# PEER expert stage of a two-layer backbone: 448 tokens dense and 192 gathered slots instead of 384 and 256

### What is the reference?

```python
def peer_ffn(h, wq, sub_keys, u_tab, v_tab):          # h: 640 tokens x 1024
    q = (x @ wq).reshape(n, PEER_HEADS, 2, PEER_DQ // 2)      # 8 heads, 2 x 128
    s = jnp.einsum('nhcd,hckd->nhck', q, sub_keys)            # 128 keys a side
    s1, i1 = lax.top_k(s[:, :, 0], 16); s2, i2 = lax.top_k(s[:, :, 1], 16)
    cand = s1[..., :, None] + s2[..., None, :]                # 256 candidates
    top, pos = lax.top_k(cand, 16)
    idx = i1 * 128 + i2 at pos                                # 128 rows of 16384 a token
    gate = softmax(top)
    act = gelu(einsum('nd,nhkd->nhk', x, u_tab[idx]))
    return einsum('nhk,nhkd->nd', gate * act, v_tab[idx])
```

### What was edited?

Gathered rows go to one and a half token tiles. The half tile's 64 tokens lie on 128 partitions, half of their slots each, so there are 192 gathers a table instead of 256, 12 in a turn instead of 16, from a ring of 6. 448 tokens are dense: the first products have 448 columns instead of 384, the gates stage has 14 tiles instead of 12, and the selection makes 50 blocks ahead instead of 52. The dense half tile is multiplied by v without a split, in plain fp32, its two halves of 512 columns on two 64-column groups of TensorE in one bank. The output sums now take seven banks, and both first products of a turn go to the eighth, one ahead of each of the first two output blocks. v has four buffers, each loaded again when its output block is done. The fold adds the two halves of the half tile's sums.

```diff
 AHEAD = 64
-PER_TILE = 11
-IN_SELECT = 52
-SPARSE = 2
-ND = NT - SPARSE * P
-ORDER = [*range(TILES - SPARSE, TILES), *range(TILES - SPARSE)]
+PER_TILE = 10
+IN_SELECT = 50
+HALF = P // 2
+FULL = 3
+ND = FULL * P + HALF
+ORDER = [4, 3, 0, 1, 2]
+OWN = (P, HALF)
...
         for kc in chunks:
-            mm = split3(pe, self.g.ps[:, slot, 0:ND], [x[:, slot, kc, :] for x in self.u2],
+            mm = split3(pe, self.g.ps[:, self.banks[slot], 0:ND], [x[:, slot, kc, :] for x in self.u2],
                         [x[:, kc, 0:ND] for x in self.g.h2], start=(kc == 0), stop=(kc == KC - 1))
         return mm
 
     def hidden(self, pe, n, slot, first=False):
         pe.wait_ge(self.u_lo, n + 1)
         if not first:
-            pe.wait_ge(self.h_taken, n - 1)
+            pe.wait_ge(self.h_taken, n - 1 if self.banks[0] != self.banks[1] else n)
         self.products(pe, slot, range(KC)).then_inc(self.h_ready, 1)
...
-    def row_numbers(self, ve, k, x, first, second, base):
-
-        k.then(ve.scalar_tensor_tensor(self.act[x][:, :], first, float(NKEY), second, ALU.mult, ALU.add))
-        k.did(ve.tensor_scalar(self.rows[x][:, :], self.act[x][:, :], base, None, ALU.add))
+        self.rows = [g.sb(st, "rows", [P, n], U32) for n in OWN]
+        self.share = [g.sb(st, "share", [P, n]) for n in OWN]
+        self.act = [g.sb(st, "act", [P, n]) for n in OWN]
+
+    def places(self, x):
+
+        if x == 0:
+            return [(slice(0, P), slice(0, P), 0)]
+        return [(slice(h * HALF, (h + 1) * HALF), slice(HALF, P), h) for h in range(2)]
+
+    def take_slots(self, ve, k, x, first, second, weight, each, base):
+
+        k.then(ve.scalar_tensor_tensor(self.act[0][:, :], first, float(NKEY), second, ALU.mult, ALU.add))
+        n = OWN[x]
+        for to, tokens, h in self.places(x):
+            slots = slice(h * n, (h + 1) * n)
+            heads = slice(h * n // TOPK, (h + 1) * n // TOPK)
+            k.did(ve.tensor_scalar(self.rows[x][to, :], self.act[0][tokens, slots], base[tokens], None, ALU.add))
+            k.did(ve.tensor_tensor(self.share[x][to, :].rearrange("p (h k) -> p h k", k=TOPK), weight[tokens, heads, :],
+                                   each[tokens, heads].unsqueeze(2).broadcast_to([tokens.stop - tokens.start, n // TOPK, TOPK]), ALU.mult))
+        k.wait()
 
...
@@ -1848,9 +1862,15 @@
             turns(sync, tile)
 
 
-RING = 8
-PER_TURN = 16
-DOT_TURNS = P // PER_TURN
+RING = 6
+PER_TURN = 12
+DOT_TURNS = (P + HALF) // PER_TURN
+
+
+def own_row(i, q):
+
+    x = int(q % 3 == 2)
+    return x, i * (4 if x else 8) + (q // 3 if x else q - q // 3)
 
...
             stores_done(pool)
             tables = d["peer_u_rows"], d["peer_v"].rearrange("l i (j d) -> (l i j) d", d=D)
-            m = 0
-            for table in tables:
-                for x in range(SPARSE):
-                    for slot in range(P):
-                        if m >= RING:
-                            pool.wait_ge(used, m - RING + 1)
-                        rows = bass.IndirectOffsetOnAxis(own.rows[x][:, slot:slot + 1], 0)
-                        pool.indirect_dma_start(ring[:, m % RING, :], None, table, rows).then_inc(row_in[m % RING], 16)
-                        m += 1
+            for m in range(2 * DOT_TURNS * PER_TURN):
+                if m >= RING:
+                    pool.wait_ge(used, m - RING + 1)
+                i, q = divmod(m, PER_TURN)
+                x, slot = own_row(i % DOT_TURNS, q)
+                rows = bass.IndirectOffsetOnAxis(own.rows[x][:, slot:slot + 1], 0)
+                pool.indirect_dma_start(ring[:, m % RING, :], None, tables[i // DOT_TURNS], rows).then_inc(row_in[m % RING], 16)
 
...
-            def turn(i, spilled, more):
-                for j in (2, 3):
-                    sync.wait_ge(v_lo, i * GB + (j - 1))
-                    load_v(i, j)
-                if spilled:
-                    for b in range(2):
-                        sync.wait_ge(w_lo, i * GB + (b + 1))
-                        load_spilled(i + 1, b)
-                    for j in (2, 3):
-                        sync.wait_ge(v_lo, i * GB + (j + 1))
-                        load_v(i + 1, j - 2)
+            def turn(i, more, loads):
+                def used_up(j):
+                    sync.wait_ge(added, i * GB + (GB + j + 1))
+
+                if more:
+                    used_up(0)
+                    load_v(i + 1, 0)
+                    load_spilled(i + 1, 0)
                     sync.wait_ge(weighed, i * GB + GB)
                     load_gates(i + 1)
-                if more:
+                    used_up(1)
+                    load_v(i + 1, 1)
+                    load_spilled(i + 1, 1)
+                if loads:
                     for b in range(2):
                         hid.load(sync, i * 2 + (AHEAD + 4 + b), b)
+                if more:
+                    for j in (2, 3):
+                        used_up(j)
...
             def tokens_first():
 
-                for x in range(SPARSE):
-                    for kc in range(KC):
-                        for j, h in enumerate(g.h2):
-                            mm = pe.matmul(g.flat[:, 1024 * (x + 1) + kc * P:1024 * (x + 1) + (kc + 1) * P],
-                                           h[:, kc, ND + x * P:ND + (x + 1) * P].bitcast(F32), g.ident, start=(j == 0), stop=(j == 1))
+                for x, at in enumerate(own_at):
+                    for to, tokens, _ in own.places(x):
+                        cols = slice(ND, NT - P) if x else slice(NT - P, NT)
+                        for kc in range(KC):
+                            for j, h in enumerate(g.h2):
+                                mm = pe.matmul(g.flat[to, at + kc * P:at + (kc + 1) * P], h[:, kc, cols].bitcast(F32), g.ident,
+                                               start=(j == 0), stop=(j == 1), skip_group_check=True)
                     mm.then_inc(turned_h, 1)
 
             def output(i, j, first=False, last=False):
 
                 pe.wait_ge(v_lo, i * GB + (j + 1))
                 pe.wait_ge(w_lo, i * GB + (j + 1))
-                for n in range(YN):
+                for n in range(2 * FULL):
                     t, half = divmod(n, 2)
-                    mm = split3(pe, g.ps[:, Y0 + n, :], [x[:, j, t * P:(t + 1) * P] for x in w2],
-                                [x[:, j, half * 512:(half + 1) * 512] for x in v2], start=first, stop=last)
+                    split3(pe, g.ps[:, Y0 + n, :], [x[:, j, t * P:(t + 1) * P] for x in w2],
+                           [x[:, j, half * 512:(half + 1) * 512] for x in v2], start=first, stop=last)
+                for half in range(2):
+                    mm = pe.matmul(g.ps[half * HALF:(half + 1) * HALF, Y0 + 2 * FULL, :], (ha if j < 2 else hh)[:, j % 2, FULL * P:ND],
+                                   v[:, j, half * 512:(half + 1) * 512], start=first, stop=last, skip_group_check=True)
                 mm.then_inc(added, 1)
 
             def turn(i, first=False, last=False):
-                for b in range(2):
-                    hid.hidden(pe, i * 2 + (AHEAD + b), b)
                 for j in range(GB):
+                    if j < 2:
+                        hid.hidden(pe, i * 2 + (AHEAD + j), j)
                     output(i, j, first and j == 0, last and j == GB - 1)
...
                 v_low(i, 2)
-                rows(0, 1)
+                rows(0, 1, 2)
                 weigh(i, 2)
-                rows(2)
+                rows(3)
                 w_low(i, 2)
                 v_low(i, 3)
-                rows(3)
+                rows(4, 5)
                 weigh(i, 3)
-                rows(4)
+                rows(6)
                 w_low(i, 3)
-                rows(5)
                 if not last:
                     hid.u_low(ve, i * 2 + (AHEAD + 2), 0)
-                rows(6)
+                rows(7)
                 if not last:
                     hid.u_low(ve, i * 2 + (AHEAD + 3), 1)
-                rows(7, 8)
+                rows(8)
                 if not last:
                     v_low(i + 1, 0)
-                rows(9, 10)
-                if not last:
                     v_low(i + 1, 1)
-                rows(11, 12)
+                rows(9, 10, 11)
                 if not last:
                     weigh(i + 1, 0)
-                rows(13)
-                if not last:
                     weigh(i + 1, 1)
                     w_low(i + 1, 0)
-                rows(14)
-                if not last:
                     w_low(i + 1, 1)
-                rows(15)
-
-            def weights_of(x):
-                ve.wait_ge(acted, x + 1)
-                ve.tensor_tensor(own.act[x][:, :], own.act[x][:, :], own.share[x][:, :], ALU.mult).then_inc(shared, 1)
 
             stores_done(ve)
...
             with ve.Fori(0, DOT_TURNS) as i:
-                turn(i, False, dot(0))
-            with ve.Fori(DOT_TURNS, 2 * DOT_TURNS) as i:
-                turn(i, False, dot(1))
-            for x in range(SPARSE):
```

(144 more changed lines are left out.)

13 lines of the change are left out of this document (7 added, 6 removed).

### What does the profiler show before the change?

The page is one execution under the profiler, slowest core; times in us unless marked ns, Lnnn a source line. Parts: engine busy times, 40 slices in busy tenths (PEclk is TensorE's granted clock), DMA queues, the critical chain, the costliest instruction groups (busy, mean ns, idle before and its releaser), DMA issues. The chain is left out here.

```text
span 5157.1 us, 78818 instructions
## 1 busy us (share of the span) xinstructions
PE 4192.3 (81%) x29134; PEld 3640.1 (71%) x29134; DVE 3765.5 (73%) x6707; ACT 1603.1 (31%) x2322; POOL 1497.4 (29%) x1046
## 2 busy tenths in 40 slices
PE   6975996888788888888778579869887788888886
PEld 4944775888777777777668257759876777777775
DVE  2245664369997999999932567533999799999997
ACT  3133542323242222222231435232333322222223
POOL 0000000000005777777600000000000076777774
PEclk8986987999998999999989779789999999999998
DMA  5140001223379999999921400011334799999996
GB/s 195 61 158 12 2 2 35 78 82 124 106 224 362 408 409 409 406 409 409 361 67 49 154 4 2 2 69 49 116 122 144 244 401 409 409 403 409 409 409 249
DMA packets 398567, 1079.12 MB, mean 209 GB/s; under 512 B 37248, under 2 KB 176768, under 8 KB 394752
## 3 DMA queue, kind: packets, MB, share of 16 engines
q1 hardware_dynamic: 250880, 539.10, 29.2%
q0 software_dynamic: 147456, 536.94, 26.3%
HBM read 996.47 MB, written 79.43 MB: 209 GB/s over the span
## 5 line engine op out<-in xcount | busy, mean ns | idle before, releaser
L1912 POOL DMA_INDIRECT ring<-peer_u_rows,rows x512 | 732.1, 1430 | 2756.7 <-issue 1333.4
L196 PE MATMUL ps<-vhi,wlo 128*128 128x512 f32 x1536 | 655.5, 427 | 276.0 <-DVE wlo L2056 275.4
L1912 POOL DMA_INDIRECT ring<-peer_v,rows x512 | 743.1, 1451 | 252.0 <-DVE acc L2074 166.1
L196 PE MATMUL ps<-hhi,ulo 128*128 128x384 f32 x2048 | 713.4, 348 | 102.1 <-DVE ulo L1473 97.8
L198 PE MATMUL ps<-hhi,uhi 128*128 128x384 f32 x2048 | 701.7, 343 | 0.0
L197 PE MATMUL ps<-hlo,uhi 128*128 128x384 f32 x2048 | 701.4, 342 | 0.0
L2074 DVE SCALAR_TENSOR_TENSOR acc<-ring,act,acc 128x1024 f32<-128x1024 f32 x512 | 660.1, 1289 | 23.1 <-DMA ring<-peer_v,rows 3.4
L2065 DVE SCALAR_TENSOR_TENSOR ring<-ring,acc 128x1024 f32<-128x1024 f32 x512 | 620.2, 1222 | 55.7 <-DMA ring<-peer_u_rows,rows 48.6
L197 PE MATMUL ps<-vlo,whi 128*128 128x512 f32 x1536 | 644.5, 420 | 0.0
L198 PE MATMUL ps<-vhi,whi 128*128 128x512 f32 x1536 | 640.8, 417 | 0.0
L196 PEld LDWEIGHTS ps<-vhi,wlo 128*128 128x128 f32 x1536 | 317.4, 207 | 369.5 <-issue 292.0
(11 more groups left out here) (333 smaller groups left out, 7844.2 us busy)
## 6 DMA issues: line engine op xcount, KB each, us to landing
u<-peer_u SPq DMA_DIRECT2D x256, 512.0 KB
v<-peer_v SPq DMA_DIRECT2D x256, 512.0 KB
gates<-stage SPq DMA_DIRECT2D x24, 2048.0 KB, 9.6
gw<-gates SPq DMA_DIRECT2D x64, 768.0 KB
mod_ring<-mod_late SPq DMA_DIRECT2D x16, 2048.0 KB, 8.8
hidden<-hh SPq DMA_DIRECT2D x128, 192.0 KB, 1.9
ha<-hidden SPq DMA_DIRECT2D x128, 192.0 KB
proj_raw<-w_proj SPq DMA_DIRECT2D x42, 512.0 KB, 3.6
```

The lines of the kernel that those rows point to most:

```text
L196: pe.matmul(out, lhs[1], rhs[0], start=start, stop=False)
L1912: pool.indirect_dma_start(ring[:, m % RING, :], None, table, rows).then_inc(row_in[m % RING], 16)
```

### How fast was the old version?

| what | value |
|---|---|
| median of 3 runs | 5168.91 us |
| the profiled execution | 5158.91 us, span 5157.1 us |
| busy: TensorE, its weight loads, VectorE, ScalarE, GpSimd | 81%, 71%, 73%, 31%, 29% |
| gathered rows, u: VectorE line 2065, 512 operations | mean 1222 ns |
| gathered rows, v: VectorE line 2074, 512 operations | mean 1289 ns |
| software DMA queue (the gathers) | 536.94 MB |
| hardware DMA queue (all else) | 539.10 MB |

### Faster or slower?

Run time went up by 0.94%.

The changed kernel takes 5215.88 us (median of 4 runs, 5202.12 to 5224.3) against 5167.24 us before (4 runs, 5161.39 to 5170.03): a ratio of 1.0094, 95% interval 1.0079 to 1.0108: slower, clear of the scatter, but by less than 2%. The profiled execution is the fastest of the four, 5202.12 us.

A forecast was written before the change was run, and what follows sets the result against it. DMA held the experts stage before; TensorE was to bound it afterwards. Gates cost 25 us a layer, experts saved 11, selection and fold added 1: 15 us a layer, 30 in both, giving 5198 us, between 5140 and 5260.

The forecast's parts named there:

- the limit of before: Experts stage before the change: DMA holds it at 406 GB/s, 31.0 us a turn, with VectorE close behind at 29.2.
- Direction: Whole kernel against the one before: slower 0.57, same 0.15, faster 0.28.
- Gates: Gates stage: two more tiles at 12.6 us each cost 25 us a layer.
- Selection: Selection stage, taken together with the fold: the two about even out, 1 us added.
- The fp32 pairs: TensorE in the experts stage: four pairs added to each turn at nearly 1 us each, 4 us.
- The other terms: TensorE's turn in the experts stage: 48 first products at about 0.205 us, 9.8 us; 72 split products, 16.3 us.
- the 11 us saving of this stage: Experts stage: turns of 30.6 us, 980 us a layer instead of 991, so 11 us a layer saved.
- TensorE as the only limit: Experts stage after the change: DMA (26.4 us a turn) and VectorE no longer bound it; TensorE does, at 30.1 us.
- That allowance: Experts stage: little slack in the chain through the reload of v, so 30.6 us a turn expected instead of 30.1.
- The other side: Experts stage: pairs under 0.9 us and TensorE without waits, 29.6 us a turn, time near 5131 us; faster 0.28.

### Why was the prediction right in its direction and time, and where its sum was wrong?

**The main cause.** The kernel became slower (ratio 1.0094) because the two further tiles of the gates stage cost 26.9 us a layer, and the experts stage, which had a quarter fewer gathered rows and should have paid for them, did not get shorter: 12 to 16 us longer a layer, as the turns of its second half took 32.2 us instead of 31.2 on average. There the change took away the limit of before (DMA: with 12 rows in a turn from a ring of 6 and nothing else changed, the old kernel took 4847.64 us instead of 5165.53, 26.0 us a turn) and put two others in its place, both at about 31 us a turn. One is TensorE's own work, 30.97 us. The other is a loop: a block of v is reloaded only when its output block is done, lands 7 to 8.7 us later, and VectorE waits for the second block 3.7 to 5.5 us in each turn before it can make the weights of the next turn's first output block. Each was shown by taking away the other: with half of the gathered rows left out the loop shrank and every turn stood at TensorE's 30.97 us (5169.53 us in all); with the half tile's fp32 products left out TensorE had 26 us of work at the full clock and the turn was still 31.1 (5217.87 us); with those products out and all loads of v moved ahead it fell to 26.4 to 27.0 us (4912.33 us), DMA full at 409 GB/s.

**Direction, time and the limit of before: right.** Forecast were 5198 us in a range of 5140 to 5260, and slower as the likeliest; measured 5215.88. That DMA held the experts stage before fits the old kernel with 12 gathered rows in a turn, whose 26.0 us are close to the 25.7 that bytes over rate give, at 409 GB/s in both; as fewer rows also took 4.4 us a turn off VectorE, that run alone does not part the two. The total came out near the forecast partly by luck: over both layers the experts stage was 49 us worse than forecast (27 us lost instead of 22 gained), and selection, fold and the start of layer 2 together 24 us better. And whoever counts a difference under 2% as the same finds a chance of only 0.15 for it in the forecast.

**Gates: right.** 12.6 us a tile were read from the stores, 25 us a layer for two tiles; the stage grew by 26.9. No run changes this stage alone; it is read from the two traces.

**Selection: mis-sized.** It was put down as even, with 1 us for selection and fold together. It became 12.5 and 15.8 us shorter. A tile of it takes 60.8 us instead of 64.8, from one copy of scores to the next: one block fewer is made ahead in each of the full tiles, so VectorE has one split of 1.2 us less, and its waits for ScalarE's high parts fell from 19.8 to 10.4 us over the stage in layer 1. That this is all of it was not tested.

**The fp32 pairs: mis-sized.** A pair is the two plain fp32 products of the dense half tile behind each output block. Nearly 1 us a pair was taken from an early stage, where sixteen records took 3.64 us, 0.91 for each round of four overlapping products; a pair costs 1.24 us. The row was misread twice. Sixteen records there are eight products, since each plain fp32 product stands in the trace as two, so a round took 1.82 us and not 0.91. And TensorE was granted half of its clock there: the same eight products took 1.92 us, 0.96 a round, where the clock was full (timeline, then busy times by stretch):

```profile
39.43 1.92 PE L340 MATMUL ps<-mod_ring,scond 128*32 128x512 f32 x16 [0.31 <-DMA mod_ring<-mod_early]
...
39.43:41.35 1.92, 1.92 (x17) 0.48 (x17) 0.00 (x0) 0.00 (x0) 0.00 (x0) 1.00 0.58 222
51.29:54.93 3.64, 3.64 (x18) 0.66 (x17) 0.00 (x0) 0.18 (x1) 0.00 (x0) 0.50 1.02 439
```

The two errors cancel by luck, and the price of a pair behind another pair came out right: made twice in a row, the second pair cost 0.94 us. What was not counted is the way from the split products to the pair and back, 0.30 us each time. The other terms held: first products of 448 columns 0.202 us against 0.205, split products 16.3 us. TensorE's own turn is 30.97 us where 30.1 was forecast, 28 us a layer more, and with it the 11 us saving of this stage became a loss.

The Trainium skill says in "TensorEngine Tiling (Array Packing)", Key Properties, that a change of tiling mode drains TensorE. The trace agrees: the pair that stands between full-width products costs 0.30 us more than one behind another pair. The number format changes there as well, and no run parts the two.

**TensorE as the only limit: wrong.** The forecast said that after the change TensorE alone bounds the stage, and allowed 0.5 us a turn for the loop through the reload of v. That allowance was about right in size, 0.7 us on average; what failed is that TensorE's work alone was thought to set the turn, since the loop is nearly as long and stays when that work shrinks. In the turn of the first half that was followed step by step the loop is 30.6 us, 0.4 below TensorE's work. In the second half it is above it: the three gathered rows that VectorE uses in it take 4.06 us up to the weights instead of 3.43, their starts 1.42 us apart instead of 1.14 (by the code, a row of v there also waits for the sum that the one before it left). There TensorE waits 0.8 us in the median turn, and turns are 32.2 us long on average.

**The other side was priced wrong.** Cheaper pairs, with no waits of TensorE, were to make the kernel faster, near 5131 us. With no pairs at all the time was 5217.87 us, as the loop stays, and TensorE, which then waits longer, was granted a lower clock: after a wait of 2.64 us the next 4.15 us had a granted clock of 0.59, for most of them the level of 1.2 instead of 2.4 GHz, with matmul starts 0.43 us apart instead of 0.23. In the changed kernel, with waits of about 0.8 us a turn, the granted clock stayed at 1.00.

The Trainium skill says in "DMA: Bandwidth & Descriptors", Issuing engines are not separate DMA queues, that transfers from SyncE and GpSimd run on the same 16 engines and interleave. The trace agrees: a 512 KB block of v lands after a median of 7.1 us in the changed kernel and after 5.0 with half of the gathers left out. That, beside the rows that VectorE uses within the loop, is how gathered rows, which cost TensorE nothing, still lengthened it.

### What carries over to other kernels?

An engine that is busy for 299 of 300 us, with 0.9 us of waits, proves one limit, not the only one: before its work is cut, look at how long before its need the next operand is ready (here 0.4 us), since a loop with so little slack takes the whole gain. When a buffer gets a second, later reader, such as a plain fp32 product beside a split, its reload moves behind that reader, and the landing time of the load enters the turn. Work that is moved from a full resource to one with slack pays only up to the next limit: add up each engine's turn and each loop afterwards, with prices measured between the neighbours that the work will have, and at the clock that it will have: the granted clock of a row belongs to its price.

### What did the runs show of the hardware?

Two plain fp32 products of 128x64 by 128x512 on two column groups cost 0.94 us a pair behind another pair and 1.24 us between full-width split products. Eight such products of 128x32 by 128x512 on four groups took 1.92 us at a granted clock of 1.00 and 3.64 at 0.50. After a wait of 2.64 us the granted clock fell to 0.59 over the next 4.15 us, so that of 2.5 us of work taken out of the loop 1.7 came back. And moving one split in VectorE's order, and ScalarE's high parts with it, with no work added, made the kernel 1.4% slower (5290.69 against 5215.88 us), as the wait for a load moved ahead of a GELU that a shared PSUM bank depends on.
